# Layer norm between stages of a two-block network: PSUM banks of the transposed tiles, order of the scaling work, and the first two weight units of a stage

## The chip, the cores and the metric

The program runs on one core of a Trainium2 chip. The metric is the device time of one execution in microseconds (us); smaller is better. The kernel before takes 2810.22 us (median of 3 runs, 2810.19 to 2810.72). Engines are named as in the profile: PE (matrix products), PEld (its weight loads), DVE (VectorE), ACT (ScalarE), POOL (GpSimd), SP (the queue that issues the weight loads).

## The reference

256 tokens of width 1024, all in fp32, go through two layers of feed-forward, token mixer, feed-forward (hidden width 2816), then through a state-space mixer, a mixture of experts, a dilated attention and a second mixture of experts. Each of these ten steps ends in a layer norm over the sum with its input:

```python
def _layer_norm(x, g, b):
    mu = jnp.mean(xf, axis=-1, keepdims=True)
    var = jnp.mean(jnp.square(xf - mu), axis=-1, keepdims=True)
    return ((xf - mu) * lax.rsqrt(var + LN_EPS) * g + b).astype(x.dtype)
...
    for l in range(DEPTH):
        x = _layer_norm(DN_ALPHA * x + 0.5 * _swiglu(x, ffn1_w1[l], ffn1_w2[l]), ln1_g[l], ln1_b[l])
        mix = _token_mix(x, w_in[l], ...)
        x = _layer_norm(DN_ALPHA * x + mix, ln2_g[l], ln2_b[l])
        x = _layer_norm(DN_ALPHA * x + 0.5 * _swiglu(x, ffn2_w1[l], ffn2_w2[l]), ln3_g[l], ln3_b[l])
...
    for i in range(DEPTH):      # mixer 0: state space, mixer 1: dilated attention
        x = _layer_norm_2(DEEPNORM_ALPHA * x + mix, ln_g[i, 0], ln_b[i, 0])
        ffn = _hierarchical_moe(x, ...)
        x = _layer_norm_2(DEEPNORM_ALPHA * x + ffn, ln_g[i, 1], ln_b[i, 1])
```

## The kernel before

**Products in parts.** A matrix product is computed at fp32 accuracy from rounded parts: a weight block (a *unit*, 128 x 1024) is split into an upper part, a rounding that ACT writes (line 218, `Units.upper`), and a lower part, the remainder that DVE writes (line 226, `Units.lower`). The activations `xT` are split in the same way. Three products are made of a unit: upper x upper, lower x upper, upper x lower, 24 instructions of 256 columns for one unit of 128 outputs (line 295, `feature_products`). The split parts of three units have room (`UNITS = 3`), so ACT may split unit n + 3 once the products of unit n are done. Each engine carries out its own list of instructions in the order written, and semaphores tie the lists together.

**The norm stage** (`norm_stage`, lines 899 to 1089) stands between two stages and is written out by hand for each engine. There are two halves of 128 tokens, t = 0 and 1, with two column halves of 512 each.

- DVE adds the product to the scaled input (948), takes statistics (949, 952), turns ACT's square root (1024) into a scale and a shift (958, 959), and normalises the last quarter itself (1007). ACT normalises the other three quarters (1030).
- PE transposes the 16 tiles of 128 x 128 into PSUM (1081). Banks 4 and 5 take t = 0, banks 6 and 7 take t = 1. Ahead of each half and behind the last it runs products on zeros, called fillers (1075 and 1085, `keep_clock`, 1116), of 512, 512 and 1024 columns.
- The tiles are copied out of PSUM with the norm's gain and shift, eight by DVE (979) and eight by ACT (1037), four at a time and only when four have been transposed. ACT then rounds quarters of `xT` into upper parts (1044), in the order 0, 2, 1, 3 of (t, half), and DVE subtracts to get the lower parts (988).
- Units of the next stage are also split here (`lead`). Unit 0 was split before the stage ended. Behind a feed-forward or a mixer, ACT rounds unit 1 right behind the first square root, and unit 2 at its end; DVE makes unit 1's lower part ahead of the four lower parts of `xT`. Behind the first mixture of experts three units are led. Ahead of a mixture of experts there are none; there ACT and DVE split the router's weights (1058, 1014).

Nine of the ten norms have this form. The first product of the next stage runs `by_arrival`: 8 products with the upper quarter parts of the first half of the columns, 4 with the lower, then 8 and 4 of the second half. All 24 of unit 0 come before unit 1.

**What waits for the norm.** A few things wait for all lower parts of `xT` (semaphore `x_parts`): in the first layer a stage that turns 16 bias tiles with PE (lines 738 to 764); the SP queue of the mixer, state-space and dilated stages before it issues its small loads and the next weights; and DVE at the start of the state-space stage. In the mixture of experts ACT rounds the rows first (2763), DVE subtracts (2820), and the router's result is read behind that.

## Time and profile before

| what | value |
|---|---|
| median of 3 runs | 2810.22 us (2810.19 to 2810.72) |
| the profiled execution, its own time | 2808.6 us |
| its span on the core | 2806.7 us |
| PE busy | 2643.6 us, 94% |
| DVE busy | 1284.0 us, 46% |
| ACT busy | 1059.4 us, 38% |
| POOL busy | 68.9 us, 2% |
| granted PE clock over the span | 0.988 |
| chain that ended last | PE 66%, DMA 17%, DVE 9%, ACT 5% |

The span is what the profiler saw of the core; the execution's own time has 1.9 us more around it, and lies 1.6 us under the median of the runs. The nine norms are found by the one DVE instruction of line 1007, which starts at 204.2, 513.3, 709.1, 905.0, 1202.5, 1398.3, 1636.6, 2124.0 and 2311.6 us. In this document a norm is named by that time. Behind 204 follows the bias stage and the first mixer, behind 513 and 1202 a second feed-forward, behind 709 the first feed-forward of layer 1, behind 905 its mixer, behind 1398 the state-space mixer, behind 1636 and 2311 a mixture of experts, behind 2124 the dilated attention. Line numbers are those of the kernel before.

### The profile page before, as it was taken

How to read it: one execution, taken by the hardware profiler on the slowest of the kernel's cores; microseconds unless marked ns; L12 is line 12 of the kernel's file. 1: busy time of each engine (PE TensorE's matmuls, PEld its weight loads, DVE VectorE, ACT ScalarE, POOL GpSimd, SP SyncE). 2: the span in 40 equal slices, each digit the busy share in tenths (PEclk: the TensorE clock that was granted, in tenths of full speed). 3: DMA queues.
4: the chain of work that ended last, by engine and by line, in shares of the span. 5: the costliest groups of instructions: out<-in, count | busy, mean ns of one | idle time of the engine just before them, and what ended most of it. 6: DMA issues, size and time to landing. Idle time of an engine off the chain costs nothing.

```text
span 2806.7 us, 40282 instructions
## 1 busy us (share of the span) xinstructions
PE 2643.6 (94%) x16574; PEld 1951.5 (70%) x16574; DVE 1284.0 (46%) x2355; ACT 1059.4 (38%) x1748; POOL 68.9 (2%) x28
## 2 busy tenths in 40 slices
PE   8999999999999999999989899989988999998996
PEld 8988988899898998889888754433336874443433
DVE  5565554755756565475677751111106653111112
ACT  4444563444444465344457641111113443111110
POOL 0001000100100100010010000000000000000000
PEclk9999999999999999999999999999999999999999
DMA  9636633565463853446353289999996339999997
GB/s 309 220 118 163 208 98 112 196 201 189 154 210 113 225 165 98 159 154 208 124 167 121 92 339 416 421 421 421 421 421 223 121 134 374 421 421 421 421 421 291
DMA packets 315366, 695.37 MB, mean 248 GB/s; under 512 B 58224, under 2 KB 243440, under 8 KB 266032
## 3 DMA queue, kind: packets, MB, share of 16 engines
q1 hardware_dynamic: 312000, 682.09, 66.1%
q10 hardware_dynamic: 3184, 10.69, 1.2%
q8 instruction: 135, 2.21, 0.3%
q14 instruction: 47, 0.39, 0.0%
HBM read 691.65 MB, written 1.08 MB: 247 GB/s over the span
## 4 chain that ended last, share of the span: by engine, by line
PE 66%; DMA 17%; DVE 9%; ACT 5%; issue 2%; SPq 1%; ACTq 0%; DVEq 0%
PE ps L295 26%; PE ps L2619 8%; PE ps L827 7%; DMA slots_over_xT<-in_moe_w_gate 6%; DMA ring<-in_moe_w_gate 6%; DMA moe_slots<-in_moe_w_gate 5%; PE ps L1605 4%; PE ps L2669 4%; PE ps L1645 3%; DVE weight_parts L226 3%; PE ps L334 2%; PE ps L306 2%; PE ps L2555 1%; ACT weight_parts L218 1%; PE ps L2636 1%
## 5 line engine op out<-in xcount | busy, mean ns | idle before, releaser
L295 PE MATMUL ps<-xT_upper,weight_parts 128*128 128x256 f32 (+1 forms) x4656 | 844.2, 285 | 17.7 <-DVE weight_parts L226 7.1
L226 DVE TENSOR_TENSOR weight_parts<-ring,weight_parts 128x1024 fp32r<-128x1024 f32 x479 | 612.0, 1281 | 491.5 <-ACT weight_parts L218 491.0
L295 PEld LDWEIGHTS ps<-xT_upper,weight_parts 128*128 128x128 f32 (+1 forms) x4656 | 718.5, 190 | 40.9 <-DVE weight_parts L226 13.7
L218 ACT ACTIVATE weight_parts<-ring 128x1024 fp32r<-128x1024 f32 x479 | 504.0, 1055 | 532.8 <-PE ps L295 320.3
L295 PE MATMUL ps<-xT_lower,weight_parts 128*128 128x256 f32 (+1 forms) x2328 | 650.9, 283 | 1.6 <-DVE xT_lower L988 1.5
L295 PEld LDWEIGHTS ps<-xT_lower,weight_parts 128*128 128x128 f32 (+1 forms) x2328 | 438.1, 190 | 3.4 <-DVE xT_lower L988 2.8
L2619 PE MATMUL ps<-ring,bias_tiles 128*64 128x512 f32 x1024 | 240.8, 595 | 24.1 <-DMA ring<-in_moe_w_gate 12.6
L2914 DVE TENSOR_TENSOR arena<-ps,arena 128x512 f32<-128x512 f32 x32 | 22.1, 692 | 468.4 <-ACT arena L2782 468.4
L827 PE MATMUL ps<-weight_parts,hidden_upper 128*128 128x512 f32 x704 | 218.5, 392 | 4.4 <-DVE hidden_lower L880 4.4
L2782 ACT ACTIVATE arena<-ps 128x512 f32<-128x512 f32 x32 | 19.1, 598 | 487.6 <-PE ps L2619 487.6
L2619 PEld LDWEIGHTS ps<-ring,bias_tiles 128*64 128x64 f32 x1024 | 78.0, 137 | 177.6 <-issue 127.0
L2619 PE MATMUL ps<-moe_slots,bias_tiles 128*64 128x512 f32 x640 | 178.2, 595 | 17.1 <-DMA moe_slots<-in_moe_w_gate 8.7
L2930 DVE SCALAR_TENSOR_TENSOR moe_rounded<-ps,bias_tiles,moe_rounded 128x512 fp32r<-128x512 f32 x64 | 48.0, 751 | 257.6 <-ACT moe_rounded L2800 257.6
L1605 PE MATMUL ps<-xT_upper,weight_parts 128*128 128x256 f32 x768 | 151.4, 297 | 0.0
L827 PEld LDWEIGHTS ps<-weight_parts,hidden_upper 128*128 128x128 f32 x704 | 128.8, 188 | 31.5 <-issue 6.7
L2619 PEld LDWEIGHTS ps<-moe_slots,bias_tiles 128*64 128x64 f32 x640 | 55.0, 137 | 121.1 <-issue 89.1
L827 PE MATMUL ps<-weight_parts,hidden_lower 128*128 128x512 f32 x352 | 137.9, 392 | 0.0
L1605 PEld LDWEIGHTS ps<-xT_upper,weight_parts 128*128 128x128 f32 x768 | 123.0, 197 | 4.2 <-issue 0.4
L2669 PE MATMUL ps<-ring,arena 128*64 128x512 f32 x512 | 114.5, 596 | 2.2 <-ACT arena L2788 2.2
L1605 PE MATMUL ps<-xT_lower,weight_parts 128*128 128x256 f32 x384 | 111.0, 289 | 0.0
L2800 ACT ACTIVATE moe_rounded<-ps,bias_tiles 128x512 fp32r<-128x512 f32 x64 | 44.0, 687 | 155.7 <-PE ps L2669 111.2
L1102 POOL TENSOR_TENSOR x_rows<-x_rows,norm_params 128x1024 f32<-128x1024 f32 x24 | 68.7, 2884 | 1359.8 <-DVE weight_parts L226 1359.3
(335 smaller groups left out, 3186.8 us busy)
## 6 DMA issues: line engine op xcount, KB each, us to landing
ring<-in_ffn_w SPq DMA_DIRECT2D x132, 1024.0 KB, 5.2
ring<-in_moe_w_up SPq DMA_DIRECT2D x64, 1024.0 KB, 26.4
ring<-in_moe_w_gate SPq DMA_DIRECT2D x64, 1024.0 KB, 26.2
ring<-in_moe_w_down SPq DMA_DIRECT2D x64, 1024.0 KB, 26.8
moe_slots<-in_moe_w_up SPq DMA_DIRECT2D x48, 1024.0 KB, 26.4
moe_slots<-in_moe_w_down SPq DMA_DIRECT2D x40, 1024.0 KB, 26.1
slots_over_xT<-in_moe_w_gate SPq DMA_DIRECT2D x32, 1024.0 KB, 27.2
moe_slots<-in_moe_w_gate SPq DMA_DIRECT2D x32, 1024.0 KB, 26.2
```

Of the source, the lines that this page charges most:

```text
L218: act.activation(self.part(n, 0), cut(self.stream.slot(pos)), ACT.Copy).then_inc(self.upper_done, 1)
L226: dve.tensor_tensor(self.part(n, 1), cut(self.stream.slot(pos)), self.part(n, 0).bitcast(F32), ALU.subtract).then_inc(self.split, 1)
L295: m = pe.matmul(out[0:rows, :], w[of_w][:, k, :], c.xTp[of_x][:, k, :], start=(at == 0), stop=(at == len(steps) - 1))
L306: m = pe.matmul(bank[:, t * S:(t + 1) * S], c.xTp[of_x][:, 4 * j + k, t * P:(t + 1) * P], w[of_w][:, k, :], start=(j == 0 and t == 0 and k ...
L334: m = pe.matmul(c.ps[:, 2 * t + half, :], parts[of_y][:, k, t * P:(t + 1) * P], w[of_w][:, half * 512:(half + 1) * 512], start=(k == 0 and ...
L827: mm = pe.matmul(ps[:, 2 * t + cols, :], h_parts[of_h][:, half, t * P:(t + 1) * P], w[of_w][:, cols * 512:(cols + 1) * 512], start=(n == 0 ...
L1102: ins = pool.tensor_tensor(c.x[:, t, :], c.x[:, t, :], c.norm[:, which, :], op)
L1605: mm = pe.matmul(ps[:, 7 - m % 2, 0:S], w[of_w][:, k, :], c.xTp[of_x][:, k, :], start=(k == 0 and (of_w, of_x) == PARTS[0]), stop=(k == KT ...
L1645: mm = pe.matmul(ps[:, bank, 0:S], w[:, k % 2, f * P:(f + 1) * P], qT[:, 4 * br + k, :], start=(k == 0), stop=(k == 3))
L2619: mm = pe.matmul(ps[e * SLOTS:(e + 1) * SLOTS, 7 - w, :], xe[m % 2][:, 4 * half + k, e0 + e * SLOTS:e0 + (e + 1) * SLOTS], rows4(piece(q, ...
L2669: mm = pe.matmul(ps[e * SLOTS:(e + 1) * SLOTS, 7 - half, :], hT[:, kk, e * SLOTS:(e + 1) * SLOTS], rows2(piece(q, i))[:, kk % 2, half * 51 ...
L2930: dve.scalar_tensor_tensor(y_parts[1][:, cols], ps[:, 7 - half, :], gate[:, 0:1], y_parts[0][:, cols].bitcast(F32), ALU.mult, ALU.subtract ...
```

## The change

- **Banks.** Of t = 0, tiles 0 and 1 go to bank 4 (copied by ACT), 2 and 3 to bank 5, 4 to 7 to bank 1 (DVE). Of t = 1, tiles 0, 1, 4, 5 go to bank 2 (DVE) and 2, 3, 6, 7 to bank 3 (ACT). PE signals every second tile, transposes 4 to 7 of t = 1 first, and DVE copies ten tiles, ACT six.
- **DVE's order.** The first scale and shift move ahead of the third statistics.
- **ACT's order.** Unit 1's rounding leaves its place behind the first square root and goes behind the last tile copies, ahead of the third and fourth rounding of `xT`; these run in the order 0, 1, 2, 3.
- **Fillers.** 512, 512, 1024 columns become 256, 512, 512.
- **Router weights.** POOL splits them instead of ACT and DVE.
- **First products.** `first_products` runs 16 products of unit 0 with the upper parts of `xT`, 16 of unit 1, then 8 and 8 with the lower parts, in all stages that begin with feature products.

```diff
-CLOCK_ROWS, CLOCK_PARTS, CLOCK_ROUTER = (512, 512), 1024, (1024, 2560, 512, 512)
+CLOCK_ROWS, CLOCK_PARTS, CLOCK_ROUTER = (256, 512), 512, (1024, 2560, 512, 512)
...
+def first_products(c, pe, n, outs, one_bank):
+    def rounds(of_x, at):
+        w, rows = c.units.both(n + at), c.units.all[n + at][2][1]
+        for k in range(KT):
+            if at == 0 and k % 4 == 0:
+                ready, each = ((c.xT_hi, 2), (c.x_parts, 1))[of_x]
+                pe.wait_ge(ready.sem, ready.at(each * (k // 4 - 1)))
+            for of_w in range(2 - of_x):
+                m = pe.matmul(outs[at][0:rows, :], w[of_w][:, k, :], c.xTp[of_x][:, k, :],
...
+    for at in range(2):
+        pe.wait_ge(c.units.split, n + at + 1)
+        rounds(0, at)
+    for at in range(2):
+        rounds(1, at).then_inc(c.units.done, 1)
...
+    def turned(t, k):
+        bank = (4, 5, 1, 1)[k // 2] if t == 0 else 2 + k // 2 % 2
...
     # vector engine
-            sums(1, 0)
+            added(1, 0)
             scales(0)
-            sums(1, 1)
+            statistics(1, 0)
+            added(1, 1)
+            statistics(1, 1)
+            raw(0, (2,))
             scales(1)
...
-            raw(0)
-            raw(1)
+            raw(0, (3,))
+            raw(1, (0, 1))
+            raw(0, (4, 5, 6, 7))
+            raw(1, (4, 5))
             for n in lead[0:1]:
                 c.units.lower(dve, n)
...
+    @block.gpsimd
+            pool.tensor_copy(c.router_parts[0], c.router_w[:, :]).then_inc(R.hi.sem, R.hi.one())
...
+            pool.tensor_tensor(c.router_parts[1], c.router_w[:, :], c.router_parts[0].bitcast(F32), ALU.subtract)
...
     # scalar engine
         deviation(0)
...
-            for n in lead[0:1]:
-                c.units.upper(act, n)
             normed(0)
+            raw(0, (0,))
         deviation(1)
-            normed(1, (0,))
-            raw(0)
-            upper(0)
-            upper(2)
-            upper(1)
-            raw(1)
-            upper(3)
+            raw(0, (1,))
+            normed(1, (0,))
+            upper(0, 2, 2)
+            raw(1, (2, 3))
+            upper(1, 3, 3)
+            raw(1, (6, 7))
+            for n in lead[0:1]:
+                c.units.upper(act, n)
+            upper(2, 0, 4)
+            upper(3, 4, 5)
             for n in lead[1:]:
                 c.units.upper(act, n)
...
-            feature_products(c, pe, plan.dt, ps[:, ONCE, 0:S], fresh=True)
-            conv_input(0)
+            first_products(c, pe, plan.dt, (ps[:, ONCE, 0:S], ps[:, 0, 0:S]), False)
```

ACT's list in the norm at 709, before, from the first square root on (`tiny` holds the statistics, `arena` the copied tiles, `weight_parts<-ring` is the rounding of a unit):

```order
L1024 ACTIVATE tiny<-tiny 128x1
L218 ACTIVATE weight_parts<-ring 128x1024
L1030 ACTIVATE x_rows<-x_rows,tiny 128x512 x2
L1024 ACTIVATE tiny<-tiny 128x1
L1030 ACTIVATE x_rows<-x_rows,tiny 128x512
L1037 ACTIVATE arena<-ps,norm_params_transposed 128x128 x4
L1044 ACTIVATE xT_upper<-arena 128x4x128 x3
L1037 ACTIVATE arena<-ps,norm_params_transposed 128x128 x4
L1044 ACTIVATE xT_upper<-arena 128x4x128
L218 ACTIVATE weight_parts<-ring 128x1024
```

And the same list of the changed kernel from the two normalised halves on, whose line numbers are its own:

```order
L1082 ACTIVATE x_rows<-x_rows,tiny 128x512 x2
L1089 ACTIVATE arena<-ps,norm_params_transposed 128x128
L1076 ACTIVATE tiny<-tiny 128x1
L1089 ACTIVATE arena<-ps,norm_params_transposed 128x128
L1082 ACTIVATE x_rows<-x_rows,tiny 128x512
L1099 ACTIVATE xT_upper<-arena 128x4x128
L1089 ACTIVATE arena<-ps,norm_params_transposed 128x128 x2
L1099 ACTIVATE xT_upper<-arena 128x4x128
L1089 ACTIVATE arena<-ps,norm_params_transposed 128x128 x2
L219 ACTIVATE weight_parts<-ring 128x1024
L1099 ACTIVATE xT_upper<-arena 128x4x128 x2
L219 ACTIVATE weight_parts<-ring 128x1024
```

Unit 1's rounding moved from behind the first square root to between the second and third rounding of `xT`; behind the last normalised part stand four tile copies where eight stood.

PE's list in the same place, before: fillers on `zeros`, transposes with `ident`, then the products of unit 0 (24) and the first of unit 1:

```order
L1116 MATMUL ps<-zeros 128x512
L1081 MATMUL ps<-ident,x_rows 128x128 x8
L1116 MATMUL ps<-zeros 128x512
L1081 MATMUL ps<-ident,x_rows 128x128 x8
L1116 MATMUL ps<-zeros 128x512 x2
L809 UNCONDITIONAL_BRANCH
L295 MATMUL ps<-xT_upper,weight_parts 128x256 x8
L295 MATMUL ps<-xT_lower,weight_parts 128x256 x4
L295 MATMUL ps<-xT_upper,weight_parts 128x256 x8
L295 MATMUL ps<-xT_lower,weight_parts 128x256 x4
L295 MATMUL ps<-xT_upper,weight_parts 128x256 x2
```

And in the changed kernel, up to the first products of unit 2:

```order
L1167 MATMUL ps<-zeros 128x256
L1133 MATMUL ps<-ident,x_rows 128x128 x8
L1167 MATMUL ps<-zeros 128x512
L1133 MATMUL ps<-ident,x_rows 128x128 x8
L1167 MATMUL ps<-zeros 128x512
L832 UNCONDITIONAL_BRANCH
L310 MATMUL ps<-xT_upper,weight_parts 128x256 x32
L310 MATMUL ps<-xT_lower,weight_parts 128x256 x16
L293 MATMUL ps<-xT_upper,weight_parts 128x256 x2
```

The 48 products of units 0 and 1 now have all uses of the lower parts of `xT` at their end, and only 8 of them come before the third and fourth upper parts are waited for.

## Rows read from the trace of the kernel before

**Rows 1.** Page, part 1: busy us of each engine, share of the span.

```profile
PE 2643.6 (94%) x16574; PEld 1951.5 (70%) x16574; DVE 1284.0 (46%) x2355; ACT 1059.4 (38%) x1748; POOL 68.9 (2%) x28
```

**Rows 2.** Timeline of ACT, norm 709: start, duration, engine, line, operation, [idle before].

```profile
705.78 1.06 ACT L218 ACTIVATE weight_parts<-ring 128x1024 fp32r<-128x1024 f32 x1
...
709.26 0.81 ACT L1030 ACTIVATE x_rows<-x_rows,tiny 128x512 f32<-128x512 f32 x1 [0.49 <-DVE tiny L959]
709.98 1.48 ACT L1037 ACTIVATE arena<-ps,norm_params_transposed 128x128 f32<-128x128 f32 x4
711.35 1.67 ACT L1044 ACTIVATE xT_upper<-arena 128x512 fp32r<-128x512 f32 x3
712.91 1.51 ACT L1037 ACTIVATE arena<-ps,norm_params_transposed 128x128 f32<-128x128 f32 x4
714.45 0.63 ACT L1044 ACTIVATE xT_upper<-arena 128x512 fp32r<-128x512 f32 x1
```

**Rows 3.** Timeline of PE, norm 709 and the first products behind it.

```profile
710.13 1.09 PE L1081 MATMUL ps<-ident,x_rows 128*128 128x128 f32 x8
...
715.20 1.15 PE L295 MATMUL ps<-xT_upper,weight_parts 128*128 128x256 f32 x8
...
719.51 0.40 PE L295 MATMUL ps<-xT_upper,weight_parts 128*128 128x256 f32 x2
```

**Rows 4.** Timeline of DVE, norm 709.

```profile
709.14 0.54 DVE L1007 TENSOR_SCALAR x_rows<-x_rows,tiny 128x512 f32<-128x512 f32 x1
...
713.29 2.52 DVE L988 TENSOR_TENSOR xT_lower<-arena,xT_upper 128x512 fp32r<-128x512 f32 x4
```

**Rows 5.** Timeline of PE, the bias stage behind norm 204.

```profile
210.94 8.86 PE L751 MATMUL ps<-bias_tiles 128*128 128x256 f32 x32 [2.91 <-DVE xT_lower L988]
```

**Rows 6.** Timeline of DVE, start of the state-space stage behind norm 1398.

```profile
1407.12 1.23 DVE L226 TENSOR_TENSOR weight_parts<-ring,weight_parts 128x1024 fp32r<-128x1024 f32 x1 [0.54 <-ACT weight_parts L218]
1408.26 0.40 DVE L2281 COPY arena<-ps 32x256 f32<-32x256 f32 x1
...
1411.09 1.51 DVE L2241 SCALAR_TENSOR_TENSOR arena<-ps,arena 128x255 f32<-128x255 f32 x3
```

**Rows 7.** Timelines of PE, SP and DVE, norm 2124 and the dilated stage.

```profile
2124.02 2.08 PE L1116 MATMUL ps<-zeros 128*128 128x512 f32 x2 [5.49 <-issue]
...
2129.30 1.23 PE L1081 MATMUL ps<-ident,x_rows 128*128 128x128 f32 x8
...
2135.06 0.34 SPq L3079 DMA_DIRECT2D bias_tiles<-in_positions  x1
...
2140.34 0.29 DVE L3241 CAST bias_tiles<-bias_tiles 128x256 f32<-128x256 int32 x1 [1.64 <-DMA bias_tiles<-in_c_dilated]
```

**Rows 8.** Timeline of ACT behind norm 1636.

```profile
1642.48 3.96 ACT L2763 ACTIVATE moe_rounded<-x_rows 128x1024 fp32r<-128x1024 f32 x2
```

**Rows 9.** Stretches: busy us by engine, granted PE clock, DMA share, GB/s.

```profile
2330.00:2340.00 10.00, 10.00 (x63) 5.79 (x63) 6.61 (x15) 3.14 (x9) 0.00 (x0) 1.00 0.38 144
2340.00:2350.00 10.00, 10.00 (x57) 4.34 (x54) 1.12 (x3) 1.75 (x2) 0.00 (x0) 1.00 1.00 397
```

**Rows 10.** Timelines of POOL and DVE, feed-forward behind norm 709.

```profile
725.06 11.64 POOL L1102 TENSOR_TENSOR x_rows<-x_rows,norm_params 128x1024 f32<-128x1024 f32 x4 [184.22 <-DVE weight_parts L226]
...
725.80 0.42 DVE L876 TENSOR_TENSOR hidden_upper<-ps,silu 128x256 fp32r<-128x256 f32 x1 [0.88 <-ACT silu L858]
...
726.60 1.16 DVE L880 TENSOR_TENSOR hidden_lower<-hidden,hidden_upper 128x256 fp32r<-128x256 f32 x1
```

**Rows 11.** Timeline of PE at the start of the program.

```profile
14.39 1.22 PE L295 MATMUL ps<-xT_lower,weight_parts 128*128 128x256 f32 x4
```

**Rows 12.** Stretches around norms 204 and 513, columns as in rows 9.

```profile
205.00:225.00 20.00, 16.48 (x85) 13.39 (x85) 10.04 (x23) 9.56 (x23) 0.00 (x0) 0.91 0.56 177
505.00:525.00 20.00, 17.88 (x105) 13.72 (x104) 17.06 (x33) 14.91 (x25) 0.00 (x0) 1.00 0.28 90
```

**Rows 13.** Timeline of PE, norm 513.

```profile
511.92 1.36 PE L1081 MATMUL ps<-ident,x_rows 128*128 128x128 f32 x8 [1.43 <-ACT x_rows L1030]
```

More of the change, by code:

```diff
@@ L1018, in _ @@
                 c.units.lower(dve, n)
+    @block.gpsimd
+    def _(pool):
+        if router:
+            pool.wait_ge(c.units.done, c.units.limit)
+            pool.wait_ge(R.landed.sem, R.landed.issued)
+            pool.tensor_copy(c.router_parts[0], c.router_w[:, :]).then_inc(R.hi.sem, R.hi.one())
+            pool.wait_ge(R.hi.sem, R.hi.at(1))
+            pool.tensor_tensor(c.router_parts[1], c.router_w[:, :], c.router_parts[0].bitcast(F32), ALU.subtract).then_inc(R.split.sem, R.split.one())
     @block.scalar
```

113 lines of the change are left out of this document (63 added, 50 removed).

## The prediction, before the run

> **What bounds the kernel now.** I read the page's busy shares first: PE works 94% of the span, DVE 46%, ACT 38% [rows 1], so time is lost only where PE stands still. Then I laid the timelines of ACT, PE and DVE side by side for one norm, the one at 709, with each instruction's start and the idle time before it. There the reader is to see one chain. DVE's own quarter ends at 709.14 + 0.54 = 709.68 [rows 4], ACT's at 709.26 + 0.81 = 710.07, and PE's last transposes end at 711.22 [rows 2, 3]. From 709.26 on ACT is never idle: one normalisation, four tile copies, three roundings, four copies, and the fourth rounding, which ends at 714.45 + 0.63 = 715.08 [rows 2]. PE's third run of products starts at 715.20, and unit 2 starts at 719.51 [rows 3]. Those are 8 + 4 products of unit 0 and 24 of unit 1, so 36 in 4.31 us or 0.12 us each. From there PE streams. Behind a norm, then, the end of ACT's fourth rounding and the products left after it decide. Unit 1's rounding at 705.78 costs nothing [rows 2]: it lies in front of a normalisation that waits for DVE in any case.
>
> **Norms 513, 709, 905 and 1202: ACT's list.** The prices are from [rows 2]. Four copies issue in 711.35 - 709.98 = 1.37 us, 0.34 each, and the last ends 0.11 later, so a copy is some 0.45 long. Roundings issue every (712.91 - 711.35) / 3 = 0.52 and last 0.63. A unit's rounding is 1.06 long, about 1.0 with its overlap.
> The first scale comes earlier on DVE, and ACT, without unit 1 in its way, normalises the first half some 0.6 us sooner. That buys no time by itself: DVE still has the same three adds and statistics to do before the second scale. The third normalisation therefore stays at 709.26. From 709.98 on the new list gives:
> - first rounding until 710.50 (its tiles were copied before);
> - a wait for the eight transposes of t = 1. They now start with DVE's quarter at 709.68 and take 1.09, so ACT goes on at 710.85;
> - two copies, the second done at 710.85 + 0.34 + 0.45 = 711.65; second rounding at 711.70, next issue at 712.22;
> - two copies until 712.9, unit 1 until 713.9, third rounding, and the fourth from 714.42 to 715.05.
>
> So the fourth rounding ends at 715.05 where it ended at 715.08. Four copies saved (1.37) and the wait shortened pay for unit 1's rounding and for two waits on ACT's own copies, and nothing is over.
> PE after that point: before, 36 products were left. Now only the 8 products of the first half are done, and 8 + 16 + 8 + 8 = 40 are left. Unit 1's lower part is ready when they need it: DVE starts it at 713.95 and it is done at 715.2, before the first 8 of the 40 are through. Four more products at 0.12 are 0.48. With the few hundredths that ACT gains I take +0.4 for each of the four norms, **+1.6**. The shorter fillers end before the products are due, so they neither hold PE up nor win anything.
>
> **What waits for the lower parts.** DVE's four subtractions stand behind unit 1's lower part, which now waits for ACT until 713.95. A unit's lower part takes 1.14 to the next issue [rows 6], so they start at 715.1 and end at 715.1 + 2.52 = 717.6 to 717.7, where they ended at 713.29 + 2.52 = 715.81 [rows 4]. That is 1.9 us later. Who waits for that:
> - Norm 204: the bias stage's PE, which stood idle for 2.91 us on just these subtractions [rows 5]. All 1.9 us count, and behind this stage units 0 and 1 have all their parts, so the new order of products costs nothing more. **+1.9**.
> - Norm 1398: the state-space stage hangs on DVE. Unit 0's last product was the 12th behind the fourth rounding and is now the 32nd, 20 x 0.12 = 2.4 later. ACT's and DVE's next unit wait for it, so the split at 1407.12 moves to 1409.5. Behind it in DVE's queue come the copy at 1408.26 (0.40) and one more split (1.14), after which the first convolution starts: 1409.5 + 1.14 + 0.4 + 1.14 = 1412.2 less 0.1 of overlap, against 1411.09 [rows 6]. **+1.0**. The bounds are 0.4 (if only the four products count) and 2.4 (if the whole delay is passed on). I take the walk.
> - Norm 2124: PE's program comes late (5.49 us on issue), its filler runs at the low clock, 2.08 us, and halving it saves 1.04 [rows 7]. The last transposes then end at 2129.30 + 1.23 - 1.04 = 2129.5. From there to the last subtraction the list needs 717.7 - 710.85 = 6.85, so 2136.35, where SP was released at 2135.06. SP's small loads hold up DVE's angles (1.64 idle at 2140.34) [rows 7]. **+1.3**. The bounds are -1.0 (the filler alone) and 2.4.
>
> SP's weight loads are issued up to 1.9 us later in the mixers too. The places ahead of them are loaded already, so I cost that at nothing. If a load were late, its 1.9 us would show before a unit's rounding.
>
> **Norms 1636 and 2311.** No unit is led here, so ACT gains: two copies fewer (0.34 each), the router's rounding gone, four copies ahead of the roundings. The walk above without the unit's 1.0 ends the fourth rounding 1.0 earlier, and the second square root loses the router's rounding in front of it, so **-1.1** each. ACT's next work is the rounding of the rows, two instructions for 3.96 us, at 1642.48 [rows 8], on which DVE's subtraction and the choice of experts depend; it moves with it. The weight stream does not hide this. Just behind the second such norm the DMA engines are busy 0.38 of the time at 144 GB/s, and ten microseconds later all of it at 397 [rows 9]: the places are full until the first expert is computed, so an earlier start moves the whole stream. **-2.2**.
> POOL's split of the router's weights (128 x 288) is a copy and a subtraction. By 11.64 us for four of 128 x 1024 [rows 10] the subtraction takes 0.8 and the copy no more. While POOL ran so, DVE's subtraction of two SBUF operands took 1.16, and the multiplication of PSUM by SBUF beside it 0.42 at the same size [rows 10]. The DVE work beside POOL's split reads the product from PSUM or one SBUF tile, so I cost it at 0; the bound is 1.4 us per norm, if each 0.7 us step of about two took three times its time.
>
> **The rest.** The program's first stage uses the new product order too. Its runs of 8, 4, 8, 4 follow each other with no idle worth a note [rows 11], so 0, with 0.3 either way. Dealing tiles by bank has no price of its own: DVE's and ACT's copies already read different banks.
>
> **Sum.** 1.6 + 1.9 + 1.0 + 1.3 - 2.2 = +3.6 us. Against the profiled execution (2808.6) that is 2812.2; the median of the runs stands 1.6 higher, so 2813.8. A change of 0.2%, 5.6 us, is about what a measurement of this kernel can tell from none, so this is no change, on its slow side.
>
> **The fillers and the clock, the first rival (slower).** In the stretch 505 to 525, PE stood idle 1.43 us before its transposes and had only a short filler between them, and the granted clock was 1.00. In 205 to 225, with 2.91 us idle, it was 0.91, that is between the levels of 2.4 and 1.2 GHz [rows 5, 12, 13]. The new list leaves PE idle from the 8th product, about 713.4, to 715.1, so 1.7 us, behind another idle 0.6 and only half the filler. If this drops the clock, the price is that of the earlier case, 0.09 x 20 = 1.8 us, in each of the norms 513, 709, 905, 1202 and 1398. From the second fall on (3.6 + 3.6 = 7.2) the kernel is measurably slower; all five give 12.6. Time 2817.4 to 2822.8. For it speaks the halved filler, against it that 1.7 lies nearer to 1.43 than to 2.91.
> The Trainium skill, page "TensorE: Matmul & The Clock Gate", section "HAM oscillation — how this bites in real kernels", says that pauses between bursts of products send the array back to half clock again and again, and that keeping it busy is the cure. By that rule taking fillers out is wrong and the sum would be 12.6; by the 1.00 of the stretch with the 1.43 us pause it stays 3.6. I go by the row.
>
> **Second rival: the experts' gain is hidden** by the weight stream or eaten by POOL. The sum is then 3.6 + 2.2 = 5.8, 2816.0. For it speaks the full DMA share from 2340 on, against it the gap in [rows 9].
>
> **Third rival: the late lower parts hurt less,** because the dilated and state-space stages have slack: 1.6 + 1.9 - 2.2 = 1.3, 2811.5.
>
> **Fourth rival: faster.** ACT's list could run tighter than I walk it, unit 1's rounding falling into the waits so that the upper parts come 1.0 earlier in all lead norms as well. The 40 products then start earlier, each of the four gives 0.4 - 1.0 = -0.6, norm 204 costs 0.9, 1398 nothing, 2124 0.3: -2.4 + 0.9 + 0.3 - 2.2 = -3.4, 2806.8. It needs another 2.2 to be measured as faster. For it speaks that DVE has finished its copies by then, against it ACT's list without a gap in [rows 2].
>
> **Chances.** Forecast 0.40, clock 0.20, hidden gain 0.12, slack 0.13, faster list 0.15. Slower by over 0.2%: three quarters of the clock case, half of the hidden gain, 0.06 of the forecast's upper tail, 0.27 in all. Faster by over 0.2%: two thirds of the last case, since its price is open downwards, 0.10. Within 0.2%: 0.63. The forecast's own range is 2811 to 2816. For 8 in 10 I reach from the faster list, 2807, to most of the clock case, 2821.
>
> **What would show it.** In norm 709 of the new profile: the fourth rounding ends 5.9 us behind the start of DVE's own quarter, as before (715.08 - 709.14), with a unit's rounding in front of the last two; unit 2's first product comes 0.4 later against the same mark. The bias stage's PE waits 1.9 longer. The first convolution of the state-space stage is 1.0 later and the dilated stage's first cast 1.3 later, against the same mark of their norms. ACT's rows rounding in the experts comes 1.1 earlier, without DVE steps stretched beside POOL. A granted clock under 1.00 around 513, 709, 905, 1202 or 1398 would show the first rival. The forecast is wrong if upper parts in the lead norms come clearly before 5.9, or if PE waits in places that I left out.

## The result and the profile after

The changed kernel takes 2824.78 us (median of 5 runs, 2820.57 to 2826.44), the kernel before 2810.51 (2810.19 to 2811.83): 1.0041 times as long, 95% interval 1.003 to 1.0051. It is slower by 0.4%, where no change was forecast (2813.8, range to 2821.0). The profiled execution is the quickest of the five, span 2818.8 us against 2806.7.

DVE's first add of a norm (line 948, now 985) is a good milestone, since nothing of a norm can start before it. The time from one to the next, before, and what the changed kernel adds in its profile (the end is the first add of the last norm):

```
from norm to norm   before     change   forecast
start to 204        197.37     -0.64     0
204 to 513          309.14     +2.43    +1.9
513 to 709          195.85     +1.89    +0.4
709 to 905          195.87     +2.03    +0.4
905 to 1202         297.49     +1.93    +0.4
1202 to 1398        195.84     +0.64    +0.4
1398 to 1636        238.12     +0.68    +1.0
1636 to 2124        487.52     -1.22    -1.1
2124 to 2311        187.41     +4.85    +1.3
2311 to the end     487.46     -0.57    -1.1
```

(Before, the first adds of 204, 1398, 1636 and 2124 start at 197.37, 1391.56, 1629.68 and 2117.20, after at 196.73, 1399.84, 1638.64 and 2124.94.) Six of the ten came within 0.65 us. Two kinds of loss were not in the sum: 1.5 us in three of the four like norms, and 3.5 us in the dilated stage.

First the three norms. Norm 1202, the fourth, has no such loss; its PE (columns as in [rows 3]):

```profile
1211.73 1.02 PE L1167 MATMUL ps<-zeros 128*128 128x512 f32 x2
1213.54 1.19 PE L310 MATMUL ps<-xT_upper,weight_parts 128*128 128x256 f32 x8 [0.79 <-ACT xT_upper L1099]
1216.13 3.11 PE L310 MATMUL ps<-xT_upper,weight_parts 128*128 128x256 f32 x24 [1.40 <-ACT xT_upper L1099]
1219.07 2.06 PE L310 MATMUL ps<-xT_lower,weight_parts 128*128 128x256 f32 x16
1220.97 0.40 PE L293 MATMUL ps<-xT_upper,weight_parts 128*128 128x256 f32 x2
```

The same place behind norm 513, and the stretches around the four norms (513, 709, 905, 1202; columns as in [rows 9]):

```profile
518.41 1.18 PE L310 MATMUL ps<-xT_upper,weight_parts 128*128 128x256 f32 x8 [0.79 <-ACT xT_upper L1099]
521.00 4.45 PE L310 MATMUL ps<-xT_upper,weight_parts 128*128 128x256 f32 x24 [1.41 <-ACT xT_upper L1099]
525.29 2.06 PE L310 MATMUL ps<-xT_lower,weight_parts 128*128 128x256 f32 x16
```

```profile
508.00:528.00 20.00, 16.14 (x92) 13.09 (x92) 15.31 (x33) 11.22 (x20) 0.00 (x0) 0.91 0.22 69
706.00:726.00 20.00, 17.04 (x97) 13.88 (x96) 15.19 (x32) 10.94 (x19) 0.00 (x0) 0.91 0.17 57
903.00:923.00 20.00, 17.03 (x92) 13.69 (x93) 14.72 (x32) 10.14 (x19) 0.00 (x0) 0.91 0.03 4
1203.00:1223.00 20.00, 16.09 (x104) 13.04 (x103) 16.20 (x33) 12.50 (x22) 0.00 (x0) 1.00 0.22 70
```

Both norms have the same pauses around the first eight products, 0.79 and 1.4 us. The same 24 products take 4.45 us behind norm 513 and 3.11 behind 1202, and the granted clock is 0.91 there and 1.00 here: part of the products ran at the lower of the two levels. Such a drop is called a fall below. That is the first rival, at 1.34 us a norm and not the 1.8 it was given. In [rows 12] the clock around 513 was 1.00.

What the forecast worked out instruction by instruction is there. ACT and DVE, norm 1202:

```profile
1213.30 0.79 ACT L1089 ACTIVATE arena<-ps,norm_params_transposed 128x128 f32<-128x128 f32 x2
1213.98 1.05 ACT L219 ACTIVATE weight_parts<-ring 128x1024 fp32r<-128x1024 f32 x1
1214.94 1.14 ACT L1099 ACTIVATE xT_upper<-arena 128x512 fp32r<-128x512 f32 x2
```

```profile
1203.36 0.68 DVE L985 SCALAR_TENSOR_TENSOR x_rows<-x_rows,ps 128x512 f32<-128x512 f32 x1
...
1210.20 0.54 DVE L1050 TENSOR_SCALAR x_rows<-x_rows,tiny 128x512 f32<-128x512 f32 x1
```

The fourth rounding ends at 1214.94 + 1.14 = 1216.08, 5.9 behind DVE's own quarter, as forecast and as in [rows 2, 4]; unit 1's rounding stands right in front. Without a fall of the clock such a norm costs 0.55 to 0.64.

Two more terms. PE, bias stage behind norm 204:

```profile
212.15 9.48 PE L774 MATMUL ps<-bias_tiles 128*128 128x256 f32 x32 [6.00 <-DVE xT_lower L1025]
```

It starts 212.15 - 196.73 = 15.42 behind the first add, where it was 210.94 - 197.37 = 13.57: +1.85, forecast 1.9. The other 0.62 are the stage itself, 9.48 for 8.86 [rows 5], again clock: 0.75 was granted during these products, 0.81 before. ACT and POOL in norm 1636, whose first add is at 1638.64:

```profile
1650.27 4.00 ACT L2816 ACTIVATE moe_rounded<-x_rows 128x1024 fp32r<-128x1024 f32 x2
```

```profile
1642.77 0.42 POOL L1068 CAST weight_parts<-router_weights 128x288 fp32r<-128x288 f32 x1 [204.57 <-PE ps L357]
1643.27 0.80 POOL L1070 TENSOR_TENSOR weight_parts<-router_weights,weight_parts 128x288 fp32r<-128x288 f32 x1
```

The rows are rounded 11.63 behind the first add, for 1642.48 - 1629.68 = 12.80 before [rows 8]: 1.17 earlier, and the whole stage moves with it. In norm 2311 they come at 2328.81 - 2317.20 = 11.61.

Now the dilated stage. PE, ACT and DVE behind norm 2124, first add at 2124.94:

```profile
2141.16 3.15 PE L310 MATMUL ps<-xT_upper,weight_parts 128*128 128x256 f32 x16 [3.60 <-DVE weight_parts L227]
2144.71 2.45 PE L310 MATMUL ps<-xT_upper,weight_parts 128*128 128x256 f32 x16 [0.40 <-DVE weight_parts L227]
2147.00 2.06 PE L310 MATMUL ps<-xT_lower,weight_parts 128*128 128x256 f32 x16
```

```profile
2140.79 2.00 ACT L219 ACTIVATE weight_parts<-ring 128x1024 fp32r<-128x1024 f32 x2
2148.20 2.02 ACT L219 ACTIVATE weight_parts<-ring 128x1024 fp32r<-128x1024 f32 x2 [5.42 <-PE ps L310]
```

```profile
2149.30 1.23 DVE L227 TENSOR_TENSOR weight_parts<-ring,weight_parts 128x1024 fp32r<-128x1024 f32 x1 [3.51 <-ACT weight_parts L219]
2150.44 0.29 DVE L3297 CAST bias_tiles<-bias_tiles 128x256 f32<-128x256 int32 x1
```

Units 0, 1 and 2 fill the three places. Unit 3 needs unit 0's place, and unit 0 is released by its last product, which is now the 40th. ACT waits 5.42 us for it, DVE waits for ACT, and the cast of the angles stands behind DVE's split in its queue. It starts 2150.44 - 2124.94 = 25.50 behind the first add; before it was 2140.34 - 2117.20 = 23.14 [rows 7]. That is +2.4 for the forecast +1.3, and the wait that ends last is another one. The remaining 2.5 of the 4.85 come later in the stage; the experiments say from what.

### The profile page after: what moved, and what is told of

Same layout as the page of the kernel before. It is cut to its first block, busy times and chain, and to the rows that moved or that the text cites. A ratio compares the mean times of both kernels' runs of the same rounds, so it can differ in the third digit from the quotient of the medians.

```text
span 2818.8 us, 40254 instructions
## 1 busy us (share of the span) xinstructions
PE 2642.1 (94%) x16556; PEld 1954.4 (69%) x16556; DVE 1288.9 (46%) x2371; ACT 1053.6 (37%) x1728; POOL 71.4 (3%) x32
## 4 chain that ended last, share of the span: by engine, by line
PE 66%; DMA 17%; DVE 9%; ACT 5%; issue 2%; SPq 1%; ACTq 0%; DVEq 0%
PE ps L293 25%; PE ps L2672 8%; PE ps L853 7%; DMA slots_over_xT<-in_moe_w_gate 6%; DMA ring<-in_moe_w_gate 6%; DMA moe_slots<-in_moe_w_gate 5%; PE ps L1658 4%; PE ps L2722 4%; PE ps L1698 3%; DVE weight_parts L227 3%; PE ps L357 2%; PE ps L329 2%; ACT weight_parts L219 2%; PE ps L310 2%; PE ps L2608 1%
## 5 line engine op out<-in xcount | busy, mean ns | idle before, releaser
L293 PE MATMUL ps<-xT_upper,weight_parts 128*128 128x256 f32 x4400 | 802.8, 285 | 12.2 <-DVE weight_parts L227 6.1
L293 PEld LDWEIGHTS ps<-xT_upper,weight_parts 128*128 128x128 f32 x4400 | 682.6, 190 | 28.8 <-DVE weight_parts L227 9.5
L293 PE MATMUL ps<-xT_lower,weight_parts 128*128 128x256 f32 x2200 | 621.4, 282 | 0.0
L293 PEld LDWEIGHTS ps<-xT_lower,weight_parts 128*128 128x128 f32 x2200 | 417.3, 190 | 0.1
L1658 PE MATMUL ps<-xT_upper,weight_parts 128*128 128x256 f32 x768 | 149.8, 295 | 0.0
L1658 PEld LDWEIGHTS ps<-xT_upper,weight_parts 128*128 128x128 f32 x768 | 121.6, 195 | 4.2 <-issue 0.4
L1658 PE MATMUL ps<-xT_lower,weight_parts 128*128 128x256 f32 x384 | 110.1, 287 | 0.0
```

The lines of the kernel that those rows point to most:

```text
L293: m = pe.matmul(out[0:rows, :], w[of_w][:, k, :], c.xTp[of_x][:, k, :], start=(k == 0 and (of_w, of_x) == PARTS[0]), stop=(k == KT - 1 and ...
L1658: mm = pe.matmul(ps[:, 7 - m % 2, 0:S], w[of_w][:, k, :], c.xTp[of_x][:, k, :], start=(k == 0 and (of_w, of_x) == PARTS[0]), stop=(k == KT ...
```

## Experiments: the clock

Each kernel was timed beside the kernel before on the same chip, but the groups ran on different chips. So the ratio to the kernel before is compared between kernels, and the mean granted clock over all runs of a kernel, since one profile shows the places of the falls in one execution only. The kernel before has 0.9876 or 0.9877 in three of the four groups of runs and 0.9871 in the last (the two with one short filler, and x15_best_long).

```
                                                 ratio (95% interval)      mean clock  runs
changed kernel                                   1.0041 (1.003 to 1.0051)    0.9832      5
the same, other chip (x0_changed)                1.0054 (1.0039 to 1.007)    0.9818      6
  + old fillers (x1_fillers)                     1.0035 (1.0021 to 1.0048)   0.9852      5
  + filler in the pause (x2_pause)               1.0041 (1.0027 to 1.0054)   0.9840      5
  + both (x8_both)                               1.0032 (1.002 to 1.0045)    0.9850      5
  + old dilated order (x4_dilated)               1.0033 (1.0021 to 1.0045)   0.9842      6
  + that, unit 0 early (x10_dilated)             1.0034 (1.0022 to 1.0046)   0.9835      6
  + that, old fillers (x11_dilated_fillers)      1.0015 (1.0006 to 1.0023)   0.9864     11
  + subtractions first (x6_parts)                1.0060 (1.0047 to 1.0073)   0.9824      5
  + router on ACT, DVE (x7_router)               1.0060 (1.0047 to 1.0073)   0.9814      5
kernel before, short fillers (x3_short)          1.0012 (1.0002 to 1.0021)   0.9851     11
  only the first short (x13_first)               1.0000 (0.9991 to 1.0009)   0.9859     11
  only the last short (x14_last)                 0.9998 (0.9989 to 1.0007)   0.9869     11
new order of all (x9_best)                       0.9987 (0.9978 to 0.9996)   0.9874     11
  short fillers (x12_best_short)                 1.0002 (0.9993 to 1.001)    0.9854     11
  longer first filler (x15_best_long)            0.9993 (0.9984 to 1.0002)   0.9865     11
```

**The changed kernel again.**

> The changed kernel as it is, beside the kernel before on the chip of this call. Its five runs so far spread over 2820.6 to 2826.4 at mean granted clocks of 0.982 to 0.985. If the spread is the clock's, the runs differ by some 0.2 to 0.4 us for each us at the lower level, the five come to 2820 to 2827 again, and a second profile shows other places of the falls: in some of the norms 513, 709, 905, 1202 and 1398, not in the same three, while the stretches without a fall agree with the first profile to 0.1 us.

Its runs went from 2820.01 to 2833.98, four of the six above the 2827 expected. PE behind norm 513 in the second profile:

```profile
523.37 1.19 PE L310 MATMUL ps<-xT_upper,weight_parts 128*128 128x256 f32 x8 [0.79 <-ACT xT_upper L1099]
525.96 3.10 PE L310 MATMUL ps<-xT_upper,weight_parts 128*128 128x256 f32 x24 [1.41 <-ACT xT_upper L1099]
```

There is no fall in the first products behind 513 and 709 here, and those stretches take 0.57 and 0.55 more than before, to a tenth what the first showed for norm 1202. Other places fell instead: 204 to 513 was 6.20 longer and 905 to 1202 3.63. So part of the falls change their place from run to run, and the runs of one kernel differ in how much of the time the clock is down: 0.979 to 0.985 here.

**Old fillers, and a filler in the pause.** The edits, on the changed kernel:

```diff
-CLOCK_ROWS, CLOCK_PARTS, CLOCK_ROUTER = (256, 512), 512, (1024, 2560, 512, 512)
+CLOCK_ROWS, CLOCK_PARTS, CLOCK_ROUTER = (512, 512), 1024, (1024, 2560, 512, 512)
```

> The changed kernel with the old fillers (512, 512, 1024 columns) and nothing else undone. In the changed kernel the clock fell to its lower level in the first products behind norms 513, 709 and 905 (24 products took 4.45 us there and 3.11 behind norm 1202), and PE stands idle 0.79 us ahead of the first eight products and 1.41 us behind them. Theory F (the halved fillers drop the clock): the falls behind 513, 709 and 905 are gone, 1.34 us each, time about 2820.5 or less against 2824.8 for the changed kernel. Theory P (the pause behind the eighth product drops it, which no filler of the old places covers): the falls stay and the time stays within 2820 to 2826; the first idle time of 0.79 us is covered, the second stays at 1.4.

```diff
         for k in range(KT):
             if at == 0 and k % 4 == 0:
+                if (of_x, k) == (0, 4) and fill:
+                    keep_clock(c, pe, fill)
...
```

> The changed kernel with the short fillers kept, and one more filler of 512 columns (1.02 us at full clock) behind the eighth of the first products in norms 513, 709, 905, 1202 and 1398; the pause of 1.41 us there shrinks to about 0.4, the products themselves start no earlier. Theory P (that pause drops the clock): no fall in those five norms, 24 products take 3.11 us in each, time 2820.5 or less against 2824.8. Theory F (the halved fillers): the falls stay, time 2823 to 2826.

> The changed kernel with the old fillers and with one filler behind the eighth product as well (x1_fillers and x2_pause together). If the falls of the clock come from both idle times together, either remedy alone takes some and both together take all that the change added: mean granted clock of the runs 0.986 to 0.988, no fall in the first products behind 513, 709, 905, 1202 and 1398, time 2817 to 2819. If the falls in the runs lie elsewhere (in the mixers, by the place alone), the clock stays at 0.984 and the time at 2820 to 2822.

PE behind norm 513 with the old fillers:

```profile
519.16 1.88 PE L1167 MATMUL ps<-zeros 128*128 128x512 f32 x4
520.98 1.18 PE L310 MATMUL ps<-xT_upper,weight_parts 128*128 128x256 f32 x8
523.57 3.10 PE L310 MATMUL ps<-xT_upper,weight_parts 128*128 128x256 f32 x24 [1.41 <-ACT xT_upper L1099]
```

and with the filler in the pause:

```profile
518.90 1.19 PE L312 MATMUL ps<-xT_upper,weight_parts 128*128 128x256 f32 x8 [0.79 <-ACT xT_upper L1101]
519.92 1.02 PE L1169 MATMUL ps<-zeros 128*128 128x512 f32 x2
521.49 3.10 PE L312 MATMUL ps<-xT_upper,weight_parts 128*128 128x256 f32 x24 [0.55 <-ACT xT_upper L1101]
```

In both profiles the 24 products run at full clock behind all four norms, and in that with both fillers too: either remedy was enough, so neither theory beat the other. x0_changed has no fall behind 513 either, so one profile proves little; all of them together say more. The five norms 513, 709, 905, 1202 and 1398 give 30 cases in the six profiles with the new order of products there, short fillers and no filler in the pause (the changed kernel twice, x4_dilated, x6_parts, x7_router, x10_dilated). In 19 of them the 24 products ran slow. In the four with old fillers, a filler in the pause, or both (x1_fillers, x2_pause, x8_both, x11_dilated_fillers) it was none of 20.

At 1.34 us a fall, 19 in six executions are some 4 us each, an estimate. The times, 2820.02, 2822.09 and 2819.21, fit that without proving it: the ratio of x1_fillers is 0.06% or 0.19% under that of the changed kernel, 1.7 or 5.3 us, which is not clear of the intervals. By the mean clock the old fillers bring back about half of what was lost (0.985, between 0.982 or 0.983 and 0.988). The filler in the pause adds nothing to that that these runs can show, and the other half is elsewhere.

**Short fillers on the kernel before.**

```diff
-CLOCK_ROWS, CLOCK_PARTS, CLOCK_ROUTER = (512, 512), 1024, (1024, 2560, 512, 512)
+CLOCK_ROWS, CLOCK_PARTS, CLOCK_ROUTER = (256, 512), 512, (1024, 2560, 512, 512)
```

> The kernel before with the short fillers (256, 512, 512 columns) alone. Theory F: the clock falls behind at least three of the norms 513, 709, 905, 1202 and 1398, 1.3 us each, time 2814 to 2817. Theory P: the long pause behind the eighth product is not there, the clock stays, time within 1 us of 2810.5, perhaps 1 us less since the first filler of norm 2124 runs at the low level and is halved.

The profile has no fall behind the five norms, against what theory F had expected. Yet eleven runs have a mean clock of 0.9851 for 0.9877 and take 0.12% more, 3.4 us, interval 0.6 to 5.9. The profiled execution was the quickest of the eleven, with a clock of 0.989, so it cannot show where the others lost theirs. The place is open, and the price is the expected one.

With one of the two fillers shortened at a time:

> The kernel before with only the filler ahead of the first transposes shortened (512 to 256 columns). Both short together gave a mean clock of 0.985 for 0.988 and 3 to 4 us more. Theory A (the filler ahead of the transposes matters: behind it PE stands idle 1.43 us, now about 1.9, and in norm 2124 it is PE's first work after 5.5 us of nothing): most of the 3 to 4 us, 2814 to 2816. Theory B (the last one matters): within 1 us of the kernel before.

> The kernel before with only the filler behind the last transposes shortened (1024 to 512 columns). It leaves PE idle up to 1.1 us more ahead of the first products, and 0.9 more ahead of the bias stage behind norm 204. Theory B: most of the 3 to 4 us is here, 2814 to 2816. Theory A: within 1 us of the kernel before. If the two shares add up, each has about half, 2812.5 to 2814.

Neither moved the time (1.0000 and 0.9998, intervals of 0.09% to either side); the clock is 0.9859 and 0.9869 beside the 0.9871 of their own group. Which of the two holds the clock stays open: a share of 1 to 2 us each is within these intervals, and so is the rival that it takes both.

**Old fillers in the version with the old dilated order.**

> x10_dilated with the old fillers. In x10_dilated the stretch from norm 2124 to 2311 took 2.6 us more than before, in the version meant to beat both, which has the same dilated stage, 0.3 less. If the fillers (and the clock they hold) make that difference, the stretch comes to 187 to 188.5 here; if it was only the luck of where the clock fell, it comes out anywhere between 187 and 192 with the count of falls in it.

The stretch from 2124 to 2311 came to 187.05, as the fillers' theory has it, and the whole went from 1.0034 to 1.0015, 5.3 us.

Over the runs of all 16 rows and those of the kernel before, a line through (span, time at the lower level) with a constant for each kernel has a slope of 0.25: a us at the lower level costs 0.25 us of time. The time at the lower level is an estimate here, 2 x (1 - granted clock) x span, and the clock is given to a thousandth, 5.6 us, which makes the slope come out a little low. In the 24 products above it is more: 1.34 us for the 2 x 0.09 x 20 = 3.6 at the lower level, 0.37 each.

## Experiments: the places

**Dilated stage.** The old order of products there:

```diff
-                            first_products(c, pe, n, [bank(0)[:, e * S:(e + 1) * S] for e in range(2)], True)
-                        elif p:
+                            arrival_products(c, pe, n, bank(0)[:, 0:S])
+                        else:
...
```

> The changed kernel with the old order of products in the dilated stage alone (24 of unit 0 by arrival, then unit 1). From the first add of norm 2124 to that of 2311 it is 187.4 us before and 192.3 in the changed kernel. Theory R (unit 3 waits for the release of unit 0, which comes with the 40th product now, was the 24th, and DVE's angles stand behind unit 3's lower part): unit 3's rounding and DVE's first cast come about 2.2 us earlier, the stretch is about 190.1. Theory U (unit 0 is itself the unit whose split was moved, so everything starts late): the order of products matters little, the stretch stays over 191.5.

```profile
2154.19 1.06 ACT L219 ACTIVATE weight_parts<-ring 128x1024 fp32r<-128x1024 f32 x1 [3.34 <-PE ps L306]
...
2156.88 0.29 DVE L3309 CAST bias_tiles<-bias_tiles 128x256 f32<-128x256 int32 x1 [0.38 <-DMA bias_tiles<-in_c_dilated]
```

The first add is at 2132.45, so unit 3 is rounded 21.74 behind it, for 2148.20 - 2124.94 = 23.26 in the changed kernel, and DVE's cast starts at 2156.88, 24.43 for 25.50. It waits for SP's loads again, as before, and comes 1.29 later than before. The stretch took 189.97, 2.3 of the 4.85 less, as theory R has it. But the release of unit 0 explains only 1.1 of that, the gain at the cast. The rest arises in the next piece of the stage, between two roundings of units by ACT, and goes with the clock (columns as in [rows 9]; the changed kernel, x4_dilated, x10_dilated and x11_dilated_fillers):

```profile
2159.78:2177.62 17.84, 14.32 (x84) 12.19 (x84) 12.13 (x19) 5.07 (x8) 0.00 (x0) 0.81 0.45 142
2166.23:2182.79 16.56, 13.14 (x85) 11.47 (x84) 12.12 (x19) 5.08 (x7) 0.00 (x0) 0.90 0.58 187
2166.77:2184.34 17.57, 14.05 (x84) 11.91 (x84) 12.14 (x19) 5.07 (x8) 0.00 (x0) 0.81 0.55 177
2155.54:2170.59 15.05, 11.53 (x84) 9.96 (x84) 12.14 (x19) 5.07 (x7) 0.00 (x0) 1.00 0.64 207
```

The same work takes 15.05 us at a granted clock of 1.00, 16.56 at 0.90 and 17.6 to 17.8 at 0.81. Then unit 0, which is one of the led units here, was split early again:

```diff
+            if lent:
+                act.wait_ge(*done[1][1])
+                c.units.upper(act, lead[0])
             normed(0)
...
```

> x4_dilated with unit 0 of the dilated stage rounded behind norm 2124's first square root again. x4_dilated took 190.0 us from the first add of norm 2124 to that of 2311, before 187.4, the changed kernel 192.3. Theory: with unit 0 split early the first products start 0.7 us or more earlier, and what is left against before is the later release of the parts of xT: 188.0 to 189.3. Rival: unit 0's lower part is hidden behind the transposes at the low clock and nothing changes: 189.7 to 190.3.

190.02, no change: the number is the rival's, but the theory's mechanism is there. The first products start 15.90 behind the first add for 16.78 in x4_dilated, and the cast 23.68 for 24.43. The 0.75 is lost again in the piece above, 17.57 us at 0.81 for 16.56 at 0.90. So the clock hides what unit 0's late rounding costs; that it costs nothing is not shown.

What was left, 2.6 us, is gone in x11_dilated_fillers, and in the version below, with a clock of 0.96 over the stretch, as before, for 0.95 here. That the fillers decide this is not shown: the stretch is 187.10 at 0.96 on the kernel before with short fillers (x3_short), and 190.37 at 0.95 in x15_best_long, which has longer fillers than before. It goes with the clock: five profiles with 0.96 have 187.05 to 187.78, four with 0.95 have 189.97 to 190.37, and the seven with the new order of products 191.97 to 193.99 at 0.94 and 0.93. Only x13_first, with 188.34 at 0.94, falls out of that row.

**The subtractions ahead of unit 1.**

```diff
-            for n in lead[0:1]:
+            for n in lead[0:1 if lent else 0]:
                 c.units.lower(dve, n)
             for n in range(4):
                 lower(n)
+            for n in lead[0:0 if lent else 1]:
+                c.units.lower(dve, n)
```

> The changed kernel with DVE's four subtractions for xT ahead of unit 1's lower part (norm 2124 left alone). Theory: the bias stage behind norm 204 waits for the last subtraction, 15.4 us behind DVE's first add in the changed kernel and 13.6 before. The four now end about 1.9 us earlier, so the bias stage starts 1.9 earlier (the stretch from norm 204 to 513 shortens by that). In norms 513, 709, 905 and 1202 unit 1's lower part is ready 0.9 after the 16 products of unit 0, so each loses 0.4 to 0.9. Rival: the bias stage's longer wait comes from the shorter filler alone and the stretch does not change. Time 2823 to 2827, by the clock.

```profile
210.82 8.86 PE L774 MATMUL ps<-bias_tiles 128*128 128x256 f32 x32 [4.19 <-DVE xT_lower L1025]
```

The first add is at 197.25, so the bias stage starts 13.57 behind it, exactly as before, and 1.85 sooner than in the changed kernel; the stretch from 204 to 513 shrank from +2.43 to +0.32. Norm 513, without a fall of the clock, cost 1.56 for about 0.55. The time, 2828.60, gained nothing (1.0060 beside 1.0041 and 1.0054 for the changed kernel; that it got worse is not clear of the intervals): what norm 204 wins, the norms with led units behind it can lose.

**Router's split on ACT and DVE.**

```diff
             normed(0)
+            if router:
...
+                act.activation(c.router_parts[0], c.router_w[:, :], ACT.Copy).then_inc(R.hi.sem, R.hi.one())
             raw(0, (0,))
...
```

> The changed kernel with the router's split on ACT (behind the first normalised half) and DVE (ahead of the subtractions) again. ACT's rounding of the rows came 12.80 us behind DVE's first add in norm 1636 before and 11.63 in the changed kernel. Theory L (ACT's list of copies and roundings made the gain, not the move to POOL): ACT waits 0.30 for DVE ahead of the second square root anyway, so the rows come at 11.7 to 11.9, and the stretches from 1636 and 2311 grow by under 0.4 each. Theory P (the move to POOL made it): the rows come at 12.4 or later and most of the 1.2 is lost.

The first add is at 1640.96:

```profile
1652.60 4.01 ACT L2813 ACTIVATE moe_rounded<-x_rows 128x1024 fp32r<-128x1024 f32 x2
```

That is 11.64 behind it, for 11.63 with POOL: theory L. The stretch from 1636 to 2124 was longer all the same, 0.51 over before where the changed kernel is 1.22 under it, because a filler of the experts' stage (4 matrix products, 1.96 us in the changed kernel) ran at the low clock:

```profile
1664.16 3.42 PE L1164 MATMUL ps<-zeros 128*128 128x512 f32 x4
1666.59 2.96 PE L2605 MATMUL ps<-moe_rounded 128*128 128x128 f32 x16
```

## A version that beats both

The fourth rounding and the 40 products behind it decide a norm. So ACT rounds unit 1 behind all four parts of `xT`, DVE splits unit 1 between its second and third subtraction (behind all four in norm 204), and PE asks for each part as late as it can; fillers and dilated stage as before.

```diff
...
+    for half in range(2):
+        pe.wait_ge(c.xT_hi.sem, c.xT_hi.at(2 * half - 2))
+        run(0, (0, 1), 0, half)
+    pe.wait_ge(c.x_parts.sem, c.x_parts.at(-1))
+    run(0, (0,), 1, 0)
+    pe.wait_ge(c.units.upper_done, n + 2)
+    for half in range(2):
+        run(1, (0,), 0, half)
+    pe.wait_ge(c.units.split, n + 2)
...
```

> A version meant to beat both: the changed kernel's banks, DVE order, POOL split and start of the program; old fillers; dilated stage as in x10_dilated; ACT rounds unit 1 behind all four parts of xT instead of ahead of the last two; DVE makes unit 1's lower part between the second and third subtraction (behind all four in norm 204); PE's first 48 products in an order that asks for each part as late as it can (16 of unit 0, 4 with a lower part of xT, 16 of unit 1, then the rest). The fourth rounding ends about 0.9 us earlier behind the first add (11.8 for 12.7), PE's pause behind the eighth product shrinks to 0.6, unit 2 starts 0.3 us earlier than before in norms 513, 709, 905 and 1202, norm 204 and 2124 as before, the two norms ahead of experts 1.0 earlier: 3 to 4 us less than before, 2806 to 2809 on this chip, clock 0.987 to 0.989. If the 40 products behind the fourth rounding decide whatever the order, the lead norms stay 0.5 slower than before and it is 2809 to 2812.

It took 2807.93 (11 runs) beside 2811.6, ratio 0.9987, interval 0.9978 to 0.9996. Norm 1202, whose first add is at 1196.29, ACT and PE:

```profile
1206.91 1.14 ACT L1124 ACTIVATE xT_upper<-arena 128x512 fp32r<-128x512 f32 x2
1207.95 2.01 ACT L219 ACTIVATE weight_parts<-ring 128x1024 fp32r<-128x1024 f32 x2
```

```profile
1204.65 1.88 PE L1190 MATMUL ps<-zeros 128*128 128x512 f32 x4
1206.47 1.18 PE L321 MATMUL ps<-xT_upper,weight_parts 128*128 128x256 f32 x8
1208.11 1.21 PE L321 MATMUL ps<-xT_upper,weight_parts 128*128 128x256 f32 x8 [0.46 <-ACT xT_upper L1124]
1209.16 0.64 PE L321 MATMUL ps<-xT_lower,weight_parts 128*128 128x256 f32 x4
1209.64 2.05 PE L321 MATMUL ps<-xT_upper,weight_parts 128*128 128x256 f32 x16
1211.53 1.68 PE L321 MATMUL ps<-xT_lower,weight_parts 128*128 128x256 f32 x12
```

The fourth rounding ends 1208.05 - 1196.29 = 11.76 behind the first add (12.72 in the changed kernel), PE has one pause of 0.46 and then none, and each of the four like norms is 0.18 to 0.27 shorter than before. With the short fillers the same order loses what it won:

> x9_best with the short fillers (256, 512, 512). The short fillers alone on the kernel before cost 0.1% (mean clock 0.985 for 0.988). Theory F (the fillers hold the clock whatever the order of work): the mean clock falls from 0.987 to about 0.985 and the time rises by some 3 us over x9_best, to 2810 to 2812. Rival: with the pause behind the eighth product short the fillers matter no more, 2807 to 2809.

2813.38, ratio 1.0002 for 0.9987, clock 0.9854 for 0.9874. A longer filler ahead of the transposes brought nothing either:

> x9_best with 1024 instead of 512 columns ahead of the first transposes. In norm 1202 the filler would end within 0.1 us of the time the transposes are due, so it costs at most 0.1 per norm and covers the 0.9 us of idle time there; in norm 2124 it is 2 us longer at the low clock and holds the transposes up by up to 2 us. Theory A: the mean clock rises over x9_best's 0.987 and the time comes out at 2804 to 2808 in spite of norm 2124. Theory B: 2808 to 2811.

2811.03 beside 2813.9, ratio 0.9993 (0.9984 to 1.0002) and a clock of 0.9865 beside 0.9871: no gain over x9_best's 0.9987, and none is excluded.

## Why the prediction was wrong

- **The failed step.** "The shorter fillers end before the products are due, so they neither hold PE up nor win anything." The first half is true, but the second priced a filler by what it delays, not by the clock it keeps. Five pairs of kernels differ in the two fillers alone. Three show the price clear of the noise (the intervals of both kernels taken together): 0.12% on the kernel before, 0.15% on the best version (0.9987 to 1.0002), 0.19% on x11_dilated_fillers against x10_dilated, so 3.4 to 5.3 us. The other two point the same way, within the noise: 0.06% or 0.19% on the changed kernel, 0.09% with a filler in the pause (x2_pause and x8_both).
- **The first rival was the outcome,** and it was held too small. It was given 0.20 because one idle time, 1.7 us, lay nearer to the 1.43 of [rows 13] than to the 2.91 of [rows 5]. That compared single pauses. The changed norm 513 has four idle times (1.27, 0.33, 0.79 and 1.41 us) where there were one long and two short (1.43, 0.22 and 0.28), and with the same pauses the clock falls in one execution and not in the next. The row of the 1.00 was one execution. The page "TensorE: Matmul & The Clock Gate" of the Trainium skill, section "HAM oscillation — how this bites in real kernels", which the prediction set against the row, says that PE is back at the lower clock after each wait between its bursts. The runs agree with its direction, 0.9877 to 0.9851 by x3_short. Its example has longer waits than the pauses here, so the 12.6 does not follow from it alone.
- **Size of the clock's part.** Mean clock 0.9832 and 0.9818 for 0.9877 is 25 to 33 us more at the lower level; at 0.25 each, 6 to 8 us, an estimate. With the forecast's other terms (3.6 - 1.3 = 2.3), 0.15 more in each of four norms and the 2.4 by which the dilated stage's cast is later, that is 11 to 13 of the 14.3 measured. What makes the rest was not shown. The runs allow a second count: with the old fillers, the old dilated order and unit 0 early (x11_dilated_fillers) 1.0015 is left, 4.2 us (1.7 to 6.5), where the 2.3 and the 0.6 make 2.9. So fillers and dilated stage hold the miss of 14.3 - 3.6 = 10.7 us, within the noise.
- **Norm 2124: the walk is right, but a later wait stands behind it.** The walk followed the late subtractions to SP and DVE's angles (+1.3); with the old order the cast is 1.29 later and waits for SP's loads (x4_dilated). It did not ask who waits for a unit to be released. That wait, for the 40th product where it was the 24th, ends last in the changed kernel and adds 1.1 at the cast. The other 2.5 of the 4.85 go with the clock, 0.94 over the stretch for 0.96. With both undone and the clock as before (x11_dilated_fillers) the stretch is 0.36 shorter than before, though its cast is still 0.99 later, so no cost of the late subtractions shows in the stage's length. The same question had been asked for norm 1398, where the walk came out: first convolution 1420.30 - 1399.84 = 20.46 behind the first add, for 19.53 before, +0.93 for +1.0.
- **Right:** ACT's list (12.72 behind the first add, unchanged), the four products more (0.55 to 0.64 for 0.4), the bias stage (+1.85 for +1.9, and x6_parts names the subtractions as its cause), the experts (-1.17 at the rows for -1.1). There x7_router shows that ACT's copies and roundings make it: the router's rounding, which the sum counted among the gains, makes 0.01. The bound for POOL was added up wrongly (two steps of 0.7 us at three times their time are 2.8 more, not 1.4), and nothing hangs on it: 11.63 with POOL's split, 11.64 without. The start, put at 0, gave -0.64 in one profile and +0.55 in the other. Its first 32 products took 5.28 us in one and 6.45 in the other, nearly all of the difference; the clock is the likely reason, but the profile shows 1.00 for both.
- **The range** ended at 2821, where the first rival's price went to 2822.8 at 1.8 us in five norms; the falls outside these norms and the release of unit 0 were in no case.

## What to carry to other kernels

Price a filler by the runs' mean granted clock, not by whether it delays a product: one that ends early and waits for nobody can still be worth 0.1 to 0.2% of the kernel. Where a change moves the last use of a buffer, follow the release to whoever waits for it, and to what stands behind that wait in the queue. When a run's events move from execution to execution, take their number from many runs and their price from one profile; and before a stretch that got longer is put down to a wait, compare the granted clock in it.

## What the runs showed that was not expected

The time of one kernel spreads with its clock: 2820.0 to 2834.0 for the changed kernel in 11 runs, 2808.8 to 2818.1 for the kernel before in 83. And the granted clock of a norm depends on more than the norm: behind norm 513 of the changed kernel, with the same instructions and the same pauses to 0.01 us, 24 products took 4.45 us in one execution and 3.10 in the next. What else decides it was not found.
